# The first quarter of the output projection, moved in part into the last mLSTM head

## What was changed

In the last head, GpSimd asks for the first quarter of the output weights as soon as the last column products are done, ahead of its four small operations for the norms, and SyncE asks for the second quarter when the head's state products are done. The high and low parts of the first quarter are made within the head: rows on ScalarE and GpSimd, weights on ScalarE and VectorE. Half of the quarter's products (pieces 0 and 1 of 4) run between the turned tiles: piece 0 after the second tile, piece 1 in two halves after the fourth and fifth. They accumulate in the four banks that held the column products. The last stage then starts with pieces 2 and 3. The low rows now overwrite `gated`, the high weights take the place of `qT` and `kT`, the high rows that of the layer's input, and the residual rows have a buffer of their own. The third quarter waits for one addition more before it uses its accumulators.

```diff
@@ SyncE, end of the head loop
+            sp.wait_ge(toks_done, TOKS * LAST + CP + FH)
+            load_w_y(sp, c, io, 1, c.w_y1_in)
@@ GpSimd
                 split_tile(n0 + 5)
+                if h == LAST:
+                    pool.wait_ge(cols_done, tile_done(n0 + FH - 1))
+                    load_w_y(pool, c, io, 0, c.w_y_in)
                 for t in range(NT):
                     rstd(h, t)
...
                 else:
-                    pool.wait_ge(cols_done, tile_done(n0 + FH - 1))
-                    load_w_y(pool, c, io)
+                    for i in range(Y_PIECES):
+                        f = slice(Y_PIECE * i, Y_PIECE * (i + 1))
+                        pool.wait_ge(y_g_high, i + 1)
+                        nc.gpsimd.tensor_tensor(c.y_g_lo[:, f, 0:SEQ], c.gated[:, f, 0:SEQ], c.y_g_hi[0][:, f, :].bitcast(F32),
+                                                ALU.subtract).then_inc(y_g_low, 1)
                 rstd(h, NT)
@@ ScalarE
                 cast_tile(n0 + 6)
+                if h == LAST:
+                    y_rows_high()
                 prompt_state(h, 0)
                 outer_of(h, 7)
-                for d in range(1, FH):
-                    prompt_state(h, d)
+                if h == LAST:
+                    y_weights_high(0)
+                    y_weights_high(1)
+                prompt_state(h, 1)
+                if h == LAST:
+                    y_weights_high(2)
+                    y_weights_high(3)
+                prompt_state(h, 2)
+                prompt_state(h, 3)
@@ VectorE
                 nc.vector.tensor_copy(sn[:], sn_ps[:]).then_inc(sn_taken, 1)
+                if not more:
+                    dve.wait_ge(cols_done, tile_done(TILES * LAST + FH - 1))
+                    for i in range(Y_PIECES):
+                        f = slice(Y_PIECE * i, Y_PIECE * (i + 1))
+                        dve.wait_ge(y_w_high, i + 1)
+                        nc.vector.tensor_tensor(c.y_w_lo[:, f, :], c.y_raw[0][:, f, :], c.y_w_hi[:, f, :].bitcast(F32),
+                                                ALU.subtract).then_inc(y_w_low, 1)
                 norm_h(h, NT)
@@ TensorE, last head
-                    for t in range(TT):
-                        turned_h(h, t)
+                    turned_h(h, 0)
+                    turned_h(h, 1)
+                    pe.wait_ge(*col_count(h, Z - 1))
+                    pe.wait_ge(y_g_low, Y_PIECES)
+                    pe.wait_ge(y_w_low, Y_PIECES)
+                    for t in range(NT):
+                        y_products(nc, c, col_ps[:, t, :], 0, 0, t)
+                    turned_h(h, 2)
+                    turned_h(h, 3)
+                    for t in range(2):
+                        y_products(nc, c, col_ps[:, t, :], 0, 1, t)
+                    turned_h(h, 4)
+                    for t in range(2, NT):
+                        y_products(nc, c, col_ps[:, t, :], 0, 1, t)
                     break
...
+def y_products(nc, c, out, q, i, t):
+    half = q % 2
+    for f in range(Y_PIECE * i, Y_PIECE * (i + 1)):
+        rows_hi = c.y_g_hi[half][:, f, t * P:(t + 1) * P]
+        rows_lo = c.y_g_lo[:, half * MF // 2 + f, t * P:(t + 1) * P]
+        hi, lo = c.y_w_hi[:, f, :], c.y_w_lo[:, f, :]
+        for k, (a, b) in enumerate(((rows_hi, hi), (rows_hi, lo), (rows_lo, hi))):
+            last = nc.tensor.matmul(out, a, b, start=(half == 0 and f == 0 and k == 0),
+                                    stop=(half == 1 and f == MF // 2 - 1 and k == 2))
+    return last
@@ build_out, ScalarE and VectorE
-            for q in range(QUARTERS):
+            for q in range(1, QUARTERS):
                 act.wait_ge(w_in[q], 16)
...
-            low_parts(0)
             low_parts(1)
@@ build_out, TensorE
-                for i in range(PIECES):
-                    pe.wait_ge(lo_ready, PIECES * q + i + 1)
+                for i in range(0 if q else MADE, PIECES):
+                    if q:
+                        pe.wait_ge(lo_ready, PIECES * (q - 1) + i + 1)
                     for t in range(NT):
-                        if n and first_f and i == 0:
-                            need(pe, added, TT * n + ORDER.index(t) - 7)
...
+                        if q == 2 and i == 0 and t >= 2:
+                            pe.wait_ge(added, t)
+                        last = y_products(nc, c, bank(n, t), q, i, t)
```

More of the change, by code:

```diff
@@ L1576, in build_mlstm @@
         blk = c.blk
-        qT = m.sb("qT_m", [P, FH, SEQ])
-        kT = m.sb("kT_m", [P, FH, SEQ])
+        qT, kT = c.qk_m[:, 0], c.qk_m[:, 1]
         v = m.sb("v_m", [P, NT, M_DIM])
@@ L1608, in build_mlstm @@
         upper = m.sb("upper", [P, P])
-        col_ps = m.ps("col_ps", [P, 4, 512])
+        col_ps = c.col_ps
         tok_ps = m.ps("tok_ps", [P, 2, 512])
@@ L1620, in build_mlstm @@
          outer_ready, new_ready, sn_used, sn_taken, n_done, n_taken, n_stored, nrow_ready, nrow_used, ns_stored, ln_var,
-         ln_rstd, ln_done, chained) = (m.sem(n + "_d") for n in (
+         ln_rstd, ln_done, chained, y_g_high, y_g_low, y_w_high, y_w_low) = (m.sem(n + "_d") for n in (
              "w_cast", "w_split", "xc_in", "xm_in", "bm_in", "n_in", "cols_done", "cols_act", "cols_dve",
@@ L1625, in build_mlstm @@
              "sn_taken", "n_done", "n_taken", "n_stored", "nrow_ready", "nrow_used", "ns_stored", "ln_var", "ln_rstd",
-             "ln_done", "chained"))
+             "ln_done", "chained", "y_g_high", "y_g_low", "y_w_high", "y_w_low"))
         taken = {"act": toks_act, "dve": toks_dve}
@@ L1872, in take_rows, with y_rows_high, y_weights_high @@
                 take(h, PR + 1, v_row[:], DEC)
+            def y_rows_high():
+                act.wait_ge(cols_done, tile_done(TILES * LAST + FH - 1))
+                for i in range(Y_PIECES):
+                    f = slice(Y_PIECE * i, Y_PIECE * (i + 1))
+                    nc.scalar.copy(c.y_g_hi[0][:, f, :], c.gated[:, f, 0:SEQ]).then_inc(y_g_high, 1)
+            def y_weights_high(i):
+                f = slice(Y_PIECE * i, Y_PIECE * (i + 1))
+                act.wait_ge(c.w_y_in, 16)
+                nc.scalar.copy(c.y_w_hi[:, f, :], c.y_raw[0][:, f, :]).then_inc(y_w_high, 1)
             def prompt_state(h, d):
@@ L1917, in _ @@
                 cast_tile(n0 + 6)
+                if h == LAST:
+                    y_rows_high()
                 prompt_state(h, 0)
                 outer_of(h, 7)
-                for d in range(1, FH):
-                    prompt_state(h, d)
+                if h == LAST:
[7 more added lines that the diff above has]
+                prompt_state(h, 3)
                 act.wait_ge(n_done, h + 1)
                 need(act, n_stored, 16 * h)
-                nc.scalar.copy(n_out, q_ps[0:1, :]).then_inc(n_taken, 1)
+                n_row = n_out if h < LAST else nrow[0:1, :]
+                if h == LAST:
+                    act.wait_ge(ns_stored, 16 * M_HEADS)
+                nc.scalar.copy(n_row, q_ps[0:1, :]).then_inc(n_taken, 1)
                 act.wait_ge(n_taken, h + 1)
-                act.dma_start(io.n_prompt[h:h + 1, :], n_out).then_inc(n_stored, 16)
+                act.dma_start(io.n_prompt[h:h + 1, :], n_row).then_inc(n_stored, 16)
                 if h < LAST:
@@ L2367, in _, with load_w_y @@
                 column(h, FH + 3)
-def load_w_y(eng, c, io):
-    eng.dma_start(c.w_y, io.m_w_out.rearrange("(f p) n -> p f n", p=P)[:, 0:MF // 2, 0:512]).then_inc(c.w_y_in, 16)
+Y_PIECE = 2
+Y_PIECES = MF // 2 // Y_PIECE
+def load_w_y(eng, c, io, q, landed):
+    n, g = divmod(q, 2)
+    eng.dma_start(c.y_raw[g], io.m_w_out.rearrange("(f p) n -> p f n", p=P)[:, g * MF // 2:(g + 1) * MF // 2,
+                                                                            n * 512:(n + 1) * 512]).then_inc(landed, 16)
+def y_products(nc, c, out, q, i, t):
[8 more added lines that the diff above has]
+    return last
 def build_out(nc, c, io):
-    F32R = mybir.dt.float32r
-    QUARTERS, HALF_F, PIECE = 4, MF // 2, 2
-    PIECES = HALF_F // PIECE
+    QUARTERS, HALF_F, PIECE, PIECES = 4, MF // 2, Y_PIECE, Y_PIECES
+    MADE = 2
     with ExitStack() as ctx:
         m = Mem(nc, ctx)
[L2385 to L2389, removed]
+        raw, w_hi, w_lo = c.y_raw, c.y_w_hi, c.y_w_lo
+        c.y_g_hi.append(m.sb("y_g_hi1", [P, HALF_F, SEQ], F32R))
+        x_p = m.sb("x1_p", [P, NT, D_MODEL])[:]
         x_s = m.sb("x1_s", [DEC, D_MODEL])
-        ps = m.ps("y_ps", [P, 8, 512])
-        w_in = [c.w_y_in] + [m.sem(f"w_in{n}_e") for n in range(1, QUARTERS)]
+        ps = m.ps("y_ps", [P, 4, 512])
+        w_in = [c.w_y_in, c.w_y1_in] + [m.sem(f"w_in{n}_e") for n in range(2, QUARTERS)]
         x_in, done, added, stored, summed, hi_ready, lo_ready, used = (m.sem(n + "_e") for n in (
@@ L2397, in bank, with turn @@
         def bank(n, t):
-            return (TT * n + ORDER.index(t)) % 8
+            if n == 0:
+                return c.col_ps[:, t, :] if t < NT else ps[:, 0, :]
```

(36 more changed lines are left out.)

## What the kernel has to compute

```python
def mlstm_layer(x, ...):                         # x: (rows, 1024), M_WIDTH = 2048, 4 heads of 512
    ...
    hn = ((hc - mu) * lax.rsqrt(var + EPS)).reshape(B, T, M_WIDTH) * out_g
    out = (hn + skip * xc) * jax.nn.silu(z)      # "gated" in the kernel: 16 tiles of 128 features x 520 columns
    return x + out @ w_out, C, n, m, new_buf     # w_out: (2048, 1024)
```

## The kernel as it stood

| | before |
|---|---|
| median of 3 runs | 1107.4 us (1106.2 to 1114.59) |
| the profiled execution's own time | 1108.81 us |
| its span | 1107.1 us |
| mean granted TensorE clock | 0.972 |
| TensorE busy (matmul) | 1026.3 us, 93% |
| VectorE, ScalarE, GpSimd busy | 624.5, 400.9, 296.6 us |
| head loop ends, last stage begins | about 999.1, 1000.15 us |

### One profiled run, no edit

One profiled execution on the slowest core, in us unless ns is written; L12 is line 12 of the kernel. 1 busy time (PEld: TensorE's weight loads), 2 busy tenths in 40 slices (PEclk: granted clock), 3 DMA queues, 4 the chain that ended last, 5 costly groups with the idle time before them and its releaser, 6 DMA issues. The chain is left out here.

```text
span 1107.1 us, 16224 instructions
## 1 busy us (share of the span) xinstructions
PE 1026.3 (93%) x5962; PEld 737.5 (67%) x5962; DVE 624.5 (56%) x1075; ACT 400.9 (36%) x705; POOL 296.6 (27%) x205
## 2 busy tenths in 40 slices
PE   6899999998869789998799999999999999988998
PEld 4677777776435489898476495838685577635776
DVE  6546778776442579996355463456236433555332
ACT  5334444333210323334545234533544353414210
POOL 2435443341000243331423233332413132100000
PEclk9999999999989889999899999999999999997999
DMA  9253455654764144454589754976478764744222
GB/s 258 76 142 83 131 141 135 152 134 127 249 223 148 42 83 155 155 163 167 165 290 288 251 171 147 303 262 205 162 229 277 255 203 159 259 152 153 76 77 78
DMA packets 167213, 191.68 MB, mean 173 GB/s; under 512 B 23430, under 2 KB 111350, under 8 KB 165574
## 3 DMA queue, kind: packets, MB, share of 16 engines
q1 hardware_dynamic: 154558, 159.15, 45.5%
q0 software_dynamic: 6000, 24.35, 7.4%
q10 hardware_dynamic: 6584, 7.23, 1.9%
HBM read 135.59 MB, written 55.22 MB: 172 GB/s over the span
## 5 line engine op out<-in xcount | busy, mean ns | idle before, releaser
L2010 DVE SCALAR_TENSOR_TENSOR state<-state,s_all,outer 128x1024 f32<-128x1024 f32 x64 | 85.1, 1358 | 88.7 <-ACT outer L1844 76.0
L2153 PE MATMUL col_ps<-h_hi,ring_hi 128*128 128x260 f32 x448 | 129.6, 289 | 0.0
L2153 PE MATMUL col_ps<-low,ring_hi 128*128 128x260 f32 x448 | 127.0, 284 | 0.0
L2153 PE MATMUL col_ps<-h_hi,ring_lo 128*128 128x260 f32 x448 | 127.0, 283 | 0.0
L685 PE MATMUL out_ps<-w_hi_a,h_hi_a 128*128 128x512 f32 x256 | 106.0, 414 | 3.8 <-POOL w_lo_a L492 3.8
L685 PE MATMUL out_ps<-w_lo_a,h_hi_a 128*128 128x512 f32 x256 | 100.9, 394 | 0.0
L685 PE MATMUL out_ps<-w_hi_a,h_lo 128*128 128x512 f32 x256 | 100.9, 394 | 0.0
L492 POOL TENSOR_TENSOR w_lo_a<-w_in,w_hi_a 128x1024 fp32r<-128x1024 f32 x28 | 77.4, 2783 | 74.2 <-PE more_ps L673 38.9
L2153 PEld LDWEIGHTS col_ps<-h_hi,ring_hi 128*128 128x128 f32 x448 | 85.3, 190 | 7.6 <-issue 7.5
L1844 ACT ACTIVATE outer<-v_bcast,k_cols 128x512 f32<-128x512 f32 x128 | 81.8, 710 | 17.2 <-DVE state L2010 11.4
L1463 PE MATMUL xm_ps<-h_hi_c,w_col_hi 128*128 128x260 f32 x304 | 87.7, 288 | 0.0
(11 more groups left out here) (339 smaller groups left out, 2066.3 us busy)
## 6 DMA issues: line engine op xcount, KB each, us to landing
state<-in_state_C SPq DMA_DIRECT2D x64, 512.0 KB, 6.1
out_C_sample<-state SPq DMA_DIRECT2D x64, 512.0 KB, 5.9
w_in<-in_a_w_in SPq DMA_DIRECT2D x64, 256.0 KB, 5.3
ring_raw<-in_m_w_in POOLq DMA_DIRECT2D x28, 512.0 KB, 7.5
shared<-in_m_w_in SPq DMA_DIRECT2D x20, 512.0 KB, 4.8
v_bcast<-keep_v_rows SPq DMA_DIRECT2D x32, 256.0 KB, 7.9
k_head<-in_cache_k SPq DMA_DIRECT2D x112, 64.0 KB, 1.9
v_pages<-in_cache_v SPq DMA_DIRECT2D x12, 512.0 KB, 6.4
```

The lines of the kernel that those rows point to most:

```text
L2010: nc.vector.scalar_tensor_tensor(out=state[:, i % 4], in0=state[:, i % 4], scalar=s_all[:, 0, h, b:b + 1], in1=outer[:, g], op0=ALU.mult, ...
L2153: last = nc.tensor.matmul(col_ps[:, u % 4, 0:HALF], a[n % RING][:, k, :], b[:, k, s * HALF:(s + 1) * HALF], start=(k == 0 and j == 0), sto ...
```

## A guess before measuring

The prediction took TensorE to bound the end: the first quarter ending 13.5 us earlier, less about 0.7 us for one more addition in the third, nets about 12.8 us. It forecast 1094.8 us, range 1091.5 to 1099.5 us.

## Timing with the edit

The edit saved 0.84% of the run time.

The changed kernel takes 1100.61 us (median of 6 runs, 1099.25 to 1102.69), the kernel before 1108.08 us in the same comparison (6 runs, 1105.97 to 1114.59). The ratio is 0.9916 with a 95% interval of 0.9893 to 0.9938. By the ratio that is 9.3 us of 1108.08, between 6.9 and 11.9 us; the two medians alone lie 7.5 us apart.

A forecast was written before the change was run, and what follows sets the result against it.

The forecast's parts named there:

- the first quarter: Last stage: with 48 of its 96 products moved into the last head, it ends near 1016.9, not 1030.42, gaining 13.5 us.
- a clock at its upper level: Last head, after TensorE's second turned tile: the granted clock stays at its upper level, where it averaged 0.72 from 990 to 1000 us.
- the stretch from the first turned tile to the last stage: 48 products (11.0 us) and three more turned tiles (2 us) end the head near 1003.0; about 1 us goes between stages.
- the sample rows and the remaining 48 products: Start of the last stage: 1.83 us for the products of the sample rows and 11.0 us for the remaining 48 products.
- The operands were ready when the second turned tile ended: Last head: the first quarter's operands were expected to be ready when TensorE ends its second turned tile at 989.98.
- the third quarter: Last stage: it needs one addition more before it gets its accumulators, giving about 0.7 us back.
- preparing the operands costs no time: Last head: conversions go into idle time of ScalarE (12.84 us), VectorE (7.27 us) and GpSimd (18.11 us), with no cost summed.
- some 5 us of waiting for conversions: Head of the last stage: the change takes away the first quarter's conversions, put at some 5 us of waiting.
- the pitch of a product: Last stage: each product takes 0.229 us, a full quarter of 96 products 22.02 us, as in the trace before.
- the chances: Whole kernel: faster by over 1% 0.63, within 1% 0.31, slower by over 1% 0.06.

## Review

### Why the prediction was right in its direction and too large in its size

**What made the gain.** The changed kernel takes 1100.61 us for 1108.08 us, because half of the first quarter's useful products run where TensorE stood idle between the turned tiles. Counted from the second state product of the last head to the end of the span, the traces give 131.25 us before, 131.6 us with the early loads and conversions alone, 128.82 us with products without use added in the gap, and 121.12 us with the change. So the conversions alone win nothing (0.35 us lost), the held clock is worth 2.8 us, and the useful products 7.7 us. These are readings of one trace each. The timed medians of the same three steps, 1110.42, 1109.59 and 1100.61 us, show the large term; they can't resolve the 2.8 us. The last term can be read in the chain: 48 products fewer in the last stage (22.53 to 11.37 us, 11.16 us), against 3.38 us more from the first turned tile to the last stage (15.13 for 11.75 us).

**Right: the first quarter.** The forecast was that the first quarter ends 13.5 us earlier, from filled gaps, a clock at its upper level and no wait. Counted from the first turned tile it ended 41.94 us later before (1030.42 - 988.48) and 28.40 us later with the change (1022.24 - 993.84): 13.54 us. That the sum meets it this closely is in part luck: the stretch from the first turned tile to the last stage was 0.4 us shorter than forecast (15.13 for 15.5 us), and the sample rows and the remaining 48 products 0.4 us longer (13.27 for 12.83 us). The operands were ready when the second turned tile ended, as forecast: the products followed it without a wait. The granted clock from 1000 to 1005 us is 1.00 for 0.50. The Trainium skill, in "TensorE: Matmul & The Clock Gate", part 1, says that the throttled clock is the default and activity releases it; the traces agree: with products without use in the gap it was 1.00 from 990 to 1005 us, where without them it fell to 0.50 and was 1.00 again from 1010 us, with TensorE busy from 1005 us on.

**Right, nearly: the third quarter.** The one further addition was put at 0.7 us. TensorE waits 1.38 us there (6.00 us from the end of the second quarter to its next products, less 4.62 us of its own work), for 0.82 us before: 0.56 us back.

**Wrong: preparing the operands costs no time.** The prediction kept the turned tiles where they were, since every engine had idle time ahead of them, and gave the preparation no term in its sum. The first turned tile starts 13.96 us after the second state product for 12.63 us, 1.33 us later. GpSimd's four subtractions (11.28 us) fell on VectorE's last state updates, which feed TensorE: 5.84 us for 2.51 us. With the low rows made on VectorE the updates took 2.51 us, the first turned tile came at 12.63 us again, and the way to the end of the span was 1.4 us shorter; the kernel took 1099.1 us (4 runs), 1.5 us less than the changed kernel, which the timed runs alone don't resolve. The prediction also spoke of some 5 us of waiting for conversions; TensorE waited 1.85 us, since it had sample products to do meanwhile; the sum did not use the 5 us. The Trainium skill, in "SBUF — State Buffer", section "Who interferes with whom", says that a VectorE instruction with two inputs in SBUF contends with a GpSimd one that reads SBUF, over shared ports that are an exclusive lock. The trace agrees: even a 128x1 multiplication took 2.32 us for 0.15 us, and ended at 987.05 us, right behind GpSimd's last subtraction at 987.03. Idle time on an engine was read, and what it shares with its neighbour was not.

**Wrong: the pitch of a product.** The sum priced products by the trace of before, 0.229 us each. With the low rows written over `gated`, 96 of them take 22.51 us for 22.02 us, 0.49 us more in each of the three full quarters, about 1.47 us. With the low rows of the second half in a buffer of their own, the second and fourth quarters took 22.04 us, and the third, whose low rows stayed, kept its slower pitch; that run's time, 1101.23 us, does not show the gain of 1 us that its trace has. Whether the length of the rows or their start sets the pitch stays open.

**The sum, with the measured terms.** 13.54 - 0.56 - 1.33 - 1.47 = 10.2 us, where the two traces show 10.1 us and the timed ratio 9.3 us (6.9 to 11.9). The forecast of 12.8 us lacked the last two terms; the 0.9 us from the trace to the ratio is within the interval. The forecast time of 1094.8 us was too low (1107.4 less 12.8 is 1094.6, so it is 0.2 us off its own sum). The measured median of 1100.61 us lies 1.1 us above the upper end of the range, beside a kernel before of 1108.08 us; the ratio times the 1107.4 us that were known is 1098.1 us, inside it. The interval of the ratio, 0.9893 to 0.9938, straddles the bound of 1% on which the chances turned.

**The same terms explain the kernel with only the loads and conversions moved into the head (1110.42 us).** There the wait of 1.85 us is gone and 96 products take 1.20 us less (24.78 to 23.58 us), and 1.33, 1.47 and 0.56 us are lost: 0.3 us slower by the sum, 0.35 us by the trace; 1.0012 times the kernel before by the runs (0.999 to 1.0034).

### What to carry to other kernels

Useful work moved into idle time of the bounding engine paid for the most part here: 11.16 us less in the last stage for 3.38 us more ahead of it. Moving only the preparations ahead of it ended a wait of 1.85 us and cost as much elsewhere. Before giving work to an idle engine, look at what its neighbour does in that stretch: here GpSimd's work in its spare time held VectorE up, and 1.33 us of that reached TensorE. And compare traces from a mark behind the code that both kernels share, or a few us ahead of the change distort it: here they made 10.1 us look like 6.1.

### What had not been expected of the hardware

The place of a stationary operand changed the rate of matmuls: 96 products of 128x128 with 128x512 took 22.51 us with the low rows (the stationary operand of one product in three) in rows of 520 values, and 22.04 us in rows of 512. A weight load, which brings in the stationary operand, took 188 ns in the kernel before and in the changed one alike, so its own time does not show it. Row length and start were not told apart.

GpSimd held VectorE up even for one value per partition (2.32 us for 0.15 us), and the four subtractions on GpSimd took from 2.351 to 3.343 us each. VectorE's own subtractions of that size took 1.22 us.
